# Branch A scores a head's latent and cached keys together in two runs of 320 columns, with three score banks; merge stages by halves in one bank

## The edit

The "cache" unit goes. Each head scores its 640 keys in two runs of 320 columns, each in a bank of its own; the score banks are three, taken in turn, and transposes and outputs move up by one bank. VectorE takes a maximum for each half and joins them; ScalarE takes one exponential for each half, straight from PSUM. The merge stages inside the attention of branch A ("z" of the first gate, from channel block 1 on) do tokens 0 to 319 in their first four fillers and tokens 320 to 639 in the last four, both in bank 7, each half copied out by itself. A group's four units stand in the order one to a step, over the same steps as before; ahead of the first step stand five units (seven before).

```diff
 def score_units(br, g):
-    return ["cache", 0, 1, 2, 3] if br == "a" else [0, 1, 2, 3]
+    return [0, 1, 2, 3]
+
+def in_two_banks(br, g):
+    return br == "a" and GROUPS[g][1] != 0

 def key_run(br, tile):
     if br == "a":
-        return 1, 4, None
+        return 1, 5, None
+
+HALF_CHUNKS = 4
+def by_halves(stage):
+    return stage[0] == "z" and stage[2] == 0 and stage[3] > 0
...
-        ahead_of_heads = len(units) > GRP and holder >= 0
         for i, e in enumerate(units):
-            n = i - ahead_of_heads
-            at = start - 1 if n < 0 else start + (end - start + 1) * n // (len(units) - ahead_of_heads)
+            at = start + (end - start + 1) * i // len(units)
...
     for j in range(1, KT_D):
-        filler.extend(chunks(("z", l, 0, j), 8))
+        filler.extend(chunks(("z", l, 0, j), HALF_CHUNKS * 2))
+        filler[-1 - HALF_CHUNKS] = (filler[-1 - HALF_CHUNKS], ("z1", l, 0, j))
...
     # bank_plan
+        elif kind == "cr" and by_halves(e[2]):
+            if e[3] == 0:
+                take((*e[2], "first"), 1, 7, until=("z1", *e[2][1:]))
+            elif e[3] == HALF_CHUNKS:
+                take(e[2], 1, 7, until=e[2])
         elif kind == "S":
-            take(e, 1, turn["S"] % 2)
-            turn["S"] += 1
+            stages = [(*e, "first"), e] if in_two_banks(*e[2:4]) else [e]
+            for stage in stages:
+                take(stage, 1, turn["S"] % (3 if e[2] == "a" else 2))
+                turn["S"] += 1
         elif kind == "T":
-            take(e, 1, 2 + turn["T"] % 2)
+            take(e, 1, (3 if e[2] == "a" else 2) + turn["T"] % 2)
...
     # TensorE
+                def half_rows(stage, i):
+                    half, u = i // HALF_CHUNKS, USERS[stage]
+                    mine = stage if half else (*stage, "first")
+                    s = PLACE[mine][0]
+                    ...
+                    if i % HALF_CHUNKS == 0:
+                        begin(mine)
+                    work = [(k, part) for k in range(KT_D) for part in range(3)]
+                    each = len(work) // HALF_CHUNKS
+                    for k, part in work[i % HALF_CHUNKS * each:(i % HALF_CHUNKS + 1) * each]:
+                        w, acts = ((w_hi, h_hi), (w_hi, h_lo), (w_lo, h_hi))[part]
+                        last = pe.matmul(ps[:, s, 0:HALF], w[:, u % RING, k * P:(k + 1) * P],
+                                         acts[:, k, half * HALF:(half + 1) * HALF], ...)
...
-                        if unit in ("heads", "cache"):
+                        elif in_two_banks(br, g):
+                            first = key_run(br, t)[0] * P
+                            runs = [(kv * GRP + unit, 0, HALF, first + half * HALF) for half in range(2)]
-                        for head, col, width, key in runs:
+                        for n, (head, col, width, key) in enumerate(runs):
+                            if n and in_two_banks(br, g):
+                                did(last, filled[s])
+                                s = begin(e)
...
     # ScalarE
-                        if unit == "cache":
-                            did(act.activation(cached[:, g % 2, :], ps[:, s, :], ACT.Copy), drained[s])
+                        if in_two_banks(br, g):
+                            for half, stage in enumerate(((*scores, "first"), scores)):
+                                s = wait_filled(act, stage)
+                                did(act.activation(p_part(br, g)[:, unit, half * HALF:(half + 1) * HALF], ps[:, s, 0:HALF], ACT.Exp,
+                                                   bias=neg[:, c % 3, unit:unit + 1],
+                                                   accum_out=sums[:, c % 3, half, unit:unit + 1]), drained[s])
                             continue
...
-                            if br == "a" and unit != "heads":
-                                wait_drained(act, ("S", l, br, g, 0))
-                                act.activation(p[:, LAT * P:], cached[:, g % 2, h * P:(h + 1) * P], ACT.Exp, bias=bias,
-                                               accum_out=sums[:, c % 3, 1, h:h + 1])
...
+                    elif kind in ("z", "z1") and by_halves(("z", *e[1:])):
+                        _, l, r, j = e
+                        half = int(kind == "z")
+                        s = wait_filled(act, e if half else ("z", l, r, j, "first"))
+                        did(act.activation(merge[:, j, half * HALF:(half + 1) * HALF], ps[:, s, 0:HALF], ACT.Copy), drained[s])
...
     # VectorE
-                        if unit == "cache":
-                            did(dve.tensor_reduce(others, by_head(ps[:, s, :]), axis=AX.X, op=ALU.max), neg_made)
-                            dve.wait_ge(neg_made, NEG_NO[e])
+                        if in_two_banks(br, g):
+                            for half, stage in enumerate(((*e, "first"), e)):
+                                s = wait_filled(dve, stage)
+                                tok = did(dve.tensor_reduce(top[:, c, half, unit:unit + 1], ps[:, s, 0:HALF], axis=AX.X, op=ALU.max))
+                            after(tok)
+                            did(dve.tensor_scalar(neg[:, c, unit:unit + 1], best[:, unit:unit + 1], others[:, unit:unit + 1], -1.0,
+                                                  ALU.max, ALU.mult), neg_made)
```

More of the change, by code:

```diff
@@ L110, in attention @@
         end = max(first[g] - ahead, start)
-        ahead_of_heads = len(units) > GRP and holder >= 0
         for i, e in enumerate(units):
-            n = i - ahead_of_heads
-            at = start - 1 if n < 0 else start + (end - start + 1) * n // (len(units) - ahead_of_heads)
+            at = start + (end - start + 1) * i // len(units)
             scores[at].append(e)
             exps[at].append(("ex", *e[1:]))
-            if score_units(br, g)[e[4]] != "cache":
-                inverses[at if at < 0 else at + 1].append(("iv", *e[1:]))
+            inverses[at if at < 0 else at + 1].append(("iv", *e[1:]))
     filler = list(filler)
@@ L281, in layer_order @@
                     *whole(("z", l, 0, 0)), queries[4], queries[0]])
-    out.append(("pool", 6, 7))
+    out.append(("pool", 7))
     filler = []
     for j in range(1, KT_D):
-        filler.extend(chunks(("z", l, 0, j), 8))
+        filler.extend(chunks(("z", l, 0, j), HALF_CHUNKS * 2))
+        filler[-1 - HALF_CHUNKS] = (filler[-1 - HALF_CHUNKS], ("z1", l, 0, j))
         filler[-1] = (filler[-1], ("z", l, 0, j))
@@ L546, in bank_plan @@
             stage = ("O",) + e[1:4]
-            take(stage, 1, 4 + turn["O"] % 2, until=stage)
+            take(stage, 1, (5 if e[2] == "a" else 4) + turn["O"] % 2, until=stage)
             turn["O"] += 1
@@ L737, in build @@
         p_lo_first = {"a": at("p_lo_a", G0, [P, 2, BW], F32R), "b": at("p_lo_b", X0 + 16384, [P, 2, BW], F32R)}
-        cached = at("cached", G0 + 4096, [P, 2, BW])
         o_sum = at("o_sum", A0 + 50176, [P, 2, 2 * P])
@@ L954, in channel_rows @@
                         did(last, filled[s])
+                def half_rows(stage, i):
+                    half, u = i // HALF_CHUNKS, USERS[stage]
+                    mine = stage if half else (*stage, "first")
+                    s = PLACE[mine][0]
+                    if i == 0:
+                        pe.wait_ge(w_ready, u + 1)
+                    if i % HALF_CHUNKS == 0:
[5 more added lines that the diff above has]
+                        last = pe.matmul(ps[:, s, 0:HALF], w[:, u % RING, k * P:(k + 1) * P],
+                                         acts[:, k, half * HALF:(half + 1) * HALF],
+                                         start=k == 0 and part == 0, stop=k == KT_D - 1 and part == 2)
+                    if i % HALF_CHUNKS == HALF_CHUNKS - 1:
+                        did(last, filled[s])
                 pe.wait_ge(silu_ready, 1)
@@ L1042, in _ @@
                                 pe.wait_ge(o_done, O_PER_LAYER * l + (10, 20)[stage[2]])
-                        channel_rows(stage, i, n)
+                        if by_halves(stage):
+                            half_rows(stage, i)
+                        else:
+                            channel_rows(stage, i, n)
                     elif kind == "kt":
@@ L1068, in _ @@
                         unit, (kv, t) = score_units(br, g)[i], GROUPS[g]
-                        s = begin(e)
+                        s = begin((*e, "first") if in_two_banks(br, g) else e)
                         if g == 0 and i == 0:
@@ L1078, in _ @@
                             wait_drained(pe, ("qt", l, br, t))
-                        if unit in ("heads", "cache"):
-                            place = KEY_PLACE[0 if unit == "heads" else CACHE]
-                            runs = [(kv * GRP + h, h * P, P, place * P) for h in range(GRP)]
+                        if unit == "heads":
+                            runs = [(kv * GRP + h, h * P, P, KEY_PLACE[0] * P) for h in range(GRP)]
+                        elif in_two_banks(br, g):
```

(23 more changed lines are left out.)

## The program it belongs to

```python
def dense_gqa(q, k, v, n_kv):                    # A: 8 query heads, 2 key/value heads of 64
    s = einsum('bqkgd,blkd->bkgql', q * d ** -0.5, k)
    return einsum('bkgql,blkd->bqkgd', softmax(s), v)
...
a_out = dense_gqa(qa, concatenate([ka, ka_ctx], axis=1), concatenate([va, va_ctx], axis=1), N_KV_A)
...
g_a, g_b, g_c = split(sigmoid(h @ w_gate + b_gate), 3)      # w_gate: 1024 x 3072
y = (g_a * ya + g_b * yb + g_c * yc) @ w_out
```

## Where the time went without the edit

| | before |
|---|---|
| time, median of 3 | 1404.26 us |
| the profiled execution: its time, its span | 1404.51 us, 1402.7 us |
| TensorE matmuls, busy | 1359.3 us (97%), 8654 instructions |
| VectorE, busy | 768.8 us (55%), 1605 |
| ScalarE, busy | 624.8 us (45%), 1298 |
| GpSimd, busy | 692.5 us (49%), 500 |
| mean granted TensorE clock | 0.997 |
| TensorE idle before score matmuls (line 1087), until the exponential of branch B, `k_lo`, the cache copy | 2.8, 1.4, 0.5 us |
| the two 128x512 matmuls of a head's scores in the timeline: start to next start | 0.32 us the first (behind transposes), 0.24 us the second |
| the step of TensorE in which ScalarE's copy of Rows 2 falls: its transposes begin | at 168.41 us, 0.35 us ahead of its score matmuls |
| TensorE idle before the transposes of branch A's probabilities (line 1097) | 2.4 us |

### One profiled run, no edit

One profiled execution on the slowest core, in us unless ns is written; L12 is line 12 of the kernel. 1 busy time (PEld: TensorE's weight loads), 2 busy tenths in 40 slices (PEclk: granted clock), 3 DMA queues, 4 the chain that ended last, 5 costly groups with the idle time before them and its releaser, 6 DMA issues.

```text
span 1402.7 us, 22465 instructions
## 1 busy us (share of the span) xinstructions
PE 1359.3 (97%) x8654; PEld 1257.5 (90%) x8654; DVE 768.8 (55%) x1605; ACT 624.8 (45%) x1298; POOL 692.5 (49%) x500
## 2 busy tenths in 40 slices
PE   7999999999999999999999999999999999999997
PEld 5898989899888899999888988998989989999985
DVE  5756773163874511656685477722468715036557
ACT  5436876234764221223264478751367633222230
POOL 3455565334565354344654566642256554445453
PEclk9999999999999999999999999999999999999999
DMA  9312001122012344354321210012121042125321
GB/s 367 131 61 80 16 31 46 61 81 74 31 46 89 107 161 155 106 200 138 129 105 47 79 61 31 31 47 78 61 68 39 31 136 72 64 76 195 133 78 75
DMA packets 36763, 126.88 MB, mean 90 GB/s; under 512 B 5041, under 2 KB 5809, under 8 KB 36657
## 3 DMA queue, kind: packets, MB, share of 16 engines
q1 hardware_dynamic: 29952, 108.54, 22.7%
q10 hardware_dynamic: 6704, 16.90, 3.3%
HBM read 119.66 MB, written 5.77 MB: 89 GB/s over the span
## 4 chain that ended last, share of the span: by engine, by line
PE 85%; DVE 5%; POOL 4%; ACT 2%; issue 2%; DVEq 0%; POOLq 0%; ACTq 0%
PE ps L950 50%; PE ps L898 6%; PE ps L900 6%; PE ps L899 6%; PE ps L1097 4%; PE ps L1087 3%; PE ps L1089 2%; PE ps L1108 2%; PE ps L1109 2%; POOL with_eps L1779 1%; POOL w_lo L1795 1%; DVE x L1760 1%; PE ps L967 1%; POOL p_f_a L1821 1%; PE ps L1116 1%
## 5 line engine op out<-in xcount | busy, mean ns | idle before, releaser
L1795 POOL TENSOR_TENSOR w_lo<-raw,w_hi 128x1024 fp32r<-128x1024 f32 x148 | 360.1, 2439 | 268.7 <-ACT w_hi L1152 182.8
L950 PE MATMUL ps<-h_hi,w_hi 128*128 128x320 f32 x1280 | 295.7, 312 | 8.8 <-DVE g_c L1700 4.6
L950 PE MATMUL ps<-h_hi,w_lo 128*128 128x320 f32 x1280 | 291.9, 309 | 0.0
L950 PE MATMUL ps<-h_lo,w_hi 128*128 128x320 f32 x1280 | 291.4, 309 | 0.0
L950 PEld LDWEIGHTS ps<-h_hi,w_hi 128*128 128x128 f32 x1280 | 218.2, 188 | 25.6 <-DVE g_c L1700 6.0
L1152 ACT ACTIVATE w_hi<-raw 128x1024 fp32r<-128x1024 f32 x148 | 154.3, 1055 | 145.8 <-DMA raw<-in_weights 67.4
L950 PEld LDWEIGHTS ps<-h_lo,w_hi 128*128 128x128 f32 x1280 | 215.1, 188 | 1.6
L950 PEld LDWEIGHTS ps<-h_hi,w_lo 128*128 128x128 f32 x1280 | 214.9, 188 | 1.8
L898 PE MATMUL ps<-w_hi,h_hi 128*128 128x512 f32 (+1 forms) x360 | 129.2, 359 | 1.2 <-POOL w_lo L1795 1.0
L900 PE MATMUL ps<-w_hi,h_lo 128*128 128x512 f32 (+1 forms) x360 | 127.6, 354 | 0.0
L899 PE MATMUL ps<-w_lo,h_hi 128*128 128x512 f32 (+1 forms) x360 | 127.5, 354 | 0.0
(11 more groups left out here) (184 smaller groups left out, 2628.8 us busy)
## 6 DMA issues: line engine op xcount, KB each, us to landing
raw<-in_weights SPq DMA_DIRECT2D x190, 512.0 KB, 3.3
raw_more<-in_weights SPq DMA_DIRECT2D x10, 512.0 KB, 10.2
x<-in_x_sample ACTq DMA_DIRECT2D x6, 512.0 KB, 8.3
x_mid<-x ACTq DMA_DIRECT2D x5, 512.0 KB, 2.6
x<-x_mid ACTq DMA_DIRECT2D x5, 512.0 KB, 7.8
y_sample<-x SPq DMA_DIRECT2D x3, 512.0 KB, 2.6
pack<-in_pack ACTq DMA_DIRECT2D x2, 528.0 KB, 6.7
x<-in_x_sample SPq DMA_DIRECT2D x2, 512.0 KB, 5.0
```

The lines of the kernel that those rows point to most:

```text
L950: last = pe.matmul(ps[:, s + half, 0:HALF], w[:, u % RING, cols], acts[:, k, half * HALF:(half + 1) * HALF], start=k == 0 and part == 0, s ...
L1795: did(pool.tensor_tensor(w_lo[:, n % RING, :], raw_tile(r), w_hi[:, n % RING, :], ALU.subtract), w_ready)
```

## On the chip

Change in run time: +0.94%.

| | before | after |
|---|---|---|
| time, median | 1404.26 us (4 runs) | 1417.03 us (4 runs, 1415.19 to 1421.16) |
| ratio, 95% interval | | 1.0094 (1.0082 to 1.0106) |
| the profiled execution: its time, its span | 1404.51, 1402.7 us | 1421.16, 1419.2 us |
| mean granted TensorE clock in it | 0.997 | 0.991 |
| span of branch A's attention (first score matmul to the next projection), layers 0 and 1 | 114.70, 113.97 us | 119.16, 123.50 us |

What follows compares the result with a forecast made beforehand. TensorE, busy 97% of the span, was taken to bound the kernel where the change acts; −7.8 us of matmuls and +12.5 us of losses gave +4.7 us, 1409 us; predicted 1408.5 us, range 1398.0 to 1416.0.

Steps and rivals of the forecast that it cites:

- the 4 us for the lead-in: Lead-in of branch A's attention, less filler between heads, and the first transposes behind it: an estimated 4 us lost.
- TensorE bounds the stage, and a matmul costs the distance to the next start: Branch A's attention: matmul starts follow almost without a gap; a head's new unit costs 0.67 us.
- a forecast 7.8: Matmul saving in branch A's attention: a group falls from 3.17 to 2.68 us, about 7.8 us over sixteen groups.
- Merge copies ahead of exponentials make the second bank late: Steps with a merge copy ahead of the exponential on ScalarE: 0.55 us lost, four a layer, 4.4 us.
- other work of ScalarE: Weight rounding and output copies ahead of exponentials on ScalarE: about 2.5 us lost.
- Two merge halves in one bank follow each other at the end: One pair of merge halves in one bank with nothing between: 0.8 us a layer, 1.6 us lost.
- The way to the other side: ScalarE sheds cache copies, third bank covers nearly every wait, matmul saving stands: 1399 us; faster by over 0.2%: chance 0.28.

## Review

### Why the prediction was wrong in size

**The main cause.** The change took the slack out of the banks. A head's scores sit in two of three banks, so TensorE can run only half a head ahead; whatever makes an exponential late (a merge copy ahead of it on ScalarE, the second of two maxima) then holds TensorE. In branch A's attention its idle time rose from 2.9 to 16.4 us, and in the profiled execution it spent 10.2 us more of that stage at half speed (an estimated 5.1 us lost), while the matmuls saved only 6.6 us. With the merge copies behind the exponentials, two lead-in fillers behind the last score unit and the stage's end cut at a merge half, the kernel took 1409.3 instead of 1417.0 us; with the second maximum left out as well, 1403.8 us, the time of the kernel before (1404.3).

The direction was forecast, the size was not: 1408.5 us, at most 1416.0, against 1417.0. Two steps failed, the 4 us for the lead-in and the clock, which was put at nothing. The terms, as the profiled execution has them in the two attention stages: −6.6 us of matmuls, +3.4 in the steady score waits, +2.2 at the end of the stage, +8.4 in the lead-in and the first transposes, +1.0 at later transposes, +5.1 of clock, together 13.5 of the 14.0 us by which the stages grew.

**TensorE bounds the stage, and a matmul costs the distance to the next start: right.** A head's unit was forecast at 0.67 us and took 0.69; a group was to save 0.49 us and five unhindered steps save 0.41 (11.72 to 11.31), 6.6 us in all for a forecast 7.8.

**Merge copies ahead of exponentials make the second bank late, four times a layer at 0.55 us; other work of ScalarE adds 2.5 us: the first right in kind and a little large, the second not there.** There were three such score waits a layer, each of which made a step of 2.38 us last 2.95: 3.4 us for a forecast 4.4. Each stood behind a merge copy, none behind weight rounding or output copies, so the 2.5 us have no score wait in the trace that answers to them. By luck this excess of 3.5 us covered a part of what the next steps missed. Putting the copies behind the exponentials removed the steady waits, and the kernel took 1412.4 us, 4.6 less. The Trainium skill, "TensorE: Matmul & The Clock Gate", table at its head, says that ScalarE's and VectorE's queues are strictly first in, first out; the trace agrees: an exponential whose maximum was ready at 129.11 began at 130.37, behind a copy that began at 130.04.

**Two merge halves in one bank follow each other at the end, 0.8 us a layer: right in kind, a little small.** That wait was 1.12 us a layer, because a copy of attention outputs (0.78 us) stood ahead of the merge copy. The merge halves alone, with the scores as before, made the kernel 3.2 us slower.

**The lead-in and the first transposes, an estimated 4 us: here the sum failed.** The waits there are 0.74 + 0.74 + 2.57 us in layer 0 and 1.53 + 0.74 + 0.74 + 2.57 us in layer 1: 9.63 us, against 1.26 before. The estimate saw fewer fillers between heads. It missed the wait of the first transposes, 5.1 of these us. VectorE, in its fixed order, keeps the first group's last reciprocal behind the maximum of the next group's head, which is the last score unit of the lead-in; behind that maximum come the reciprocal and GpSimd's scaling (1.3 us), and TensorE has nothing left to do meanwhile. In the kernel before, two fillers (128.51 to 130.32) and a head's scores stood between the next group's first unit and the transposes, which waited 0.38 us. A late bank ahead of the maximum isn't the reason: with the merge copies behind the exponentials the wait was 2.67 us. More filler in the lead-in (thirteen instead of eight) left it at 2.67 us too and made the kernel take 1424.4 us; two of the same eight moved behind the last score unit brought it to 0.82 us and the kernel to 1413.5.

**Not in the sum at all: the clock.** In the profiled execution TensorE ran at half speed for 13.6 us within the two attention stages, in stretches that began behind these waits, against 3.4 us before. Half of the extra 10.2 us is lost, an estimated 5.1 us. The four runs of the changed kernel show the same: 1415.2 and 1415.3 us at a mean granted clock of 0.997, 1418.8 at 0.993, 1421.2 at 0.991. Even at the old clock of 0.997 the loss is 10.9 us.

**The way to the other side, ScalarE sheds the cache copies and the third bank covers nearly every wait, 1399 us: did not come.** ScalarE was 9.2 us less busy in the two stages (172.02 to 162.85), but its order, not its load, decided.

What stays open: the two limits were taken away only in part. Even with all three changes of order and the second maximum left out, 2.0 us of waiting stayed in layer 1, where VectorE comes late from the queries, and 2.7 us for merge bank 7. That three score banks are too few is read from the traces; no run had a fourth score bank, or a second one for the merge halves, as all eight are taken. The Trainium skill, "PSUM — Partial Sum Buffer", section "The four PSUM rules", says that one matmul's output is at most one bank, 512 columns of float32; no run here shows that limit.

### What to carry to other kernels

When an operand is split over two buffers of a rotating set of three, count how far the producer can still run ahead (here half a unit), and follow the way back of each buffer through every in-order queue, with whatever stands ahead in it. Waits lie one behind the other: if taking one away gains little, look in the trace for the one that ends last, and repeat the experiment once that is gone. Compare runs at the same granted clock before saying that a change gained nothing. Price a shorter piece of work together with the idle time that it uncovers, and expect the clock to charge for that idle time again.

### What the runs showed of the hardware

Waits of TensorE of 0.7 to 2.6 us, with short work between, were followed by 3.4 to 6.8 us at a granted clock of 0.5, though, by the mean granted clock (0.997 to 0.991), not in every execution alike: the changed kernel's time moved between 1415.2 and 1421.2 us with it. The kernel with two lead-in fillers moved behind the last score unit had waits of up to 2.4 us in these stages too, but no such stretch in its profiled execution, and its four times lie within 1.5 us.

The first wide matmul behind four short transposes costs more than the others: 0.23 us to the next start for 320 columns, 0.15 for the one behind it (179.96, 180.19, 180.34). As this comes once a step, splitting a head into two runs did not pay it twice.
